# The order of TensorE's groups in a tile: keys and queries turned ahead of the convolved inputs

## The chip, the cores and the metric

The kernel runs on one core of a Trainium2 chip. The metric is the device time of one launch in microseconds (us). The engines are named as in the profile: PE is TensorE, PEld its weight loads, DVE is VectorE, ACT ScalarE, POOL GpSimd, SP SyncE.

## The reference

One layer of a hybrid encoder runs over a prompt of 1024 tokens and a sample of 64 tokens, all in float32. Each sequence passes two sub-layers:

```python
h = adaln(x, p['norm1_g'], sh1, sc1)
mix, st = token_mixers(h, p, conv_hist, ssm0, past)
x = x + g1[:, None, :] * mix
h2 = adaln(x, p['norm2_g'], sh2, sc2)
x = x + g2[:, None, :] * peer(h2, p['peer_wq'], p['peer_keys'], p['peer_u'], p['peer_v'])
```

`token_mixers` takes columns of one projection of h. A state-space mixer (SSD) convolves its columns over four tokens, and computes within a chunk `einsum(cb * decay, x * dt)` with a carried state. A forgetting attention (FoX, four heads of 64) takes normalised queries and keys, adds the cumulative log of a gate to the scores and runs a causal softmax; the sample also has 512 past tokens. A gated MLP mixes within 128 tokens. `peer` looks up, for each token, 8 heads times 16 experts out of 16384 and gathers a row of two tables for each.

## The kernel before, in words

The kernel has two blocks with a barrier between them. The first computes the first sub-layer in nine tiles: tile 0 is the sample (64 rows), tiles 1 to 8 the prompt, 128 rows each. The second computes `peer`; its GpSimd queue gathers 8 KB rows for each pair of token and expert.

Each engine runs its own list, and semaphores tie the lists together. The order within an engine is the order of the code, written out by hand in `tile(n)` of each engine. In a tile, PE projects h (L376, L388), sums the gate logs (L401, L402), and forms the decay exponents (L408). Then come the groups that this case is about:

- L413 turns five blocks of `xc`, the convolved and activated inputs, into banks 0 and 1, and L416 multiplies its B and C parts. The group waits for `conv` and signals `xtok_mm`.
- L422 and L425 turn `ka` and `qa`, the augmented keys and queries of four heads, into banks 2 and 3. In the profile they stand under L332, the line of the helper `turn`. They wait for `xbc_copied` and `k_aug` and signal `kT_mm` and `qT_mm`.
- L433 and L434 make the scores of the tile's own keys. They wait for `kT` and `qT`, ACT's copies of the two banks into `kc` and `qT` (L595, L597). They signal `own_scores`.
- L445 makes the scores against earlier keys, in up to two chunks of 512 for each head, HB(n) in number: none in tile 1, one in tiles 0 and 2 to 5, two in tiles 6 to 8. From the third on each waits until DVE has reduced the one two before it (`hist_max`), since two banks are used in turn.
- L452 to L454 make the SSD output and the state, and wait for `M` and `xde` from DVE. Then the queries are turned again with their maxima in them, scores are made by key (L472, L475), weighed (L483, L484), and the MLP mixed (L494), the mixture turned and projected out (L511).

DVE's list in the same stretch: L757 makes `k_aug` from the sums and L759 moves the carry. Then it waits for `xtok_mm` and copies the turned inputs (L763, L764), masks (L766), scales (L770, L773) and multiplies the decays (L777, signals `M`). Only behind that come the maxima of the own scores (L781, waits for `own_scores`) and of the history scores (L787), which let PE go on in L445.

ACT's list: the gelu (L585), two small exponentials (L587, L588), the exponentials of the decays into `E` (L592, waits for L408), the two copies L595 and L597.

Of the kernel before, what the change touches and what calls it, by code (L numbers as in the profile page):

```python
# [11 lines left out]
P = 128  # L12
# [6 lines left out]
H, HD, G, NS = 8, 64, 2, 64  # L19
# [54 lines left out]
def build(nc, a, o):  # L74


    with ExitStack() as ctx:
        sems = {}

        def sb(name, shape, dt=F32):  # L80
            return ctx.enter_context(nc.sbuf_tensor(name, shape, dt))

        def sem(name):
            if name not in sems:
                sems[name] = ctx.enter_context(nc.semaphore(name))
            return sems[name]

        bank = [ctx.enter_context(nc.psum_tensor(f"bank{i}", [P, 512], F32)) for i in range(8)]
# [3 lines left out]
        ident, ones, upto, after = (sb(n, [P, P]) for n in ("ident", "ones", "upto", "after"))  # L92
# [20 lines left out]
        def sa(name, shape, dt=F32):  # L113
            return PA.enter_context(nc.sbuf_tensor(name, shape, dt))

        with PA:
# [19 lines left out]
            xc = sa("xc", [P, NB, P])  # L136
# [170 lines left out]
            def _(pe):  # L307
# [23 lines left out]
                def turn(out, src, w):  # L331
                    return pe.transpose(out, src, ident[0:w, 0:w])  # L332
# [17 lines left out]
                for j in range(NPAST):  # L350
# [9 lines left out]
                    for h in range(FH):  # L360
                        mm = pe.transpose(bank[6][0:AUG, h * P:(h + 1) * P], ka[:, h, :], ident[:, :])
                    mm.then_inc(sem("past_turned"), 1)

                def tile(n):
                    T, HT, last = T_OF(n), HIST(n), n == NT
# [8 lines left out]
                    for b in range(NB):  # L374
                        for k in range(KD):
                            mm = pe.matmul(bank[2 + b // 4][:, (b % 4) * P:(b % 4) * P + T], win[:, k, b * P:(b + 1) * P], hT[:, k, 0:T],  # L376
                                           start=(k == 0), stop=(k == KD - 1))
# [8 lines left out]
                    for bk, col, w, name in ((7, C_VFD, N_VFD, "vfd_mm"), (5, C_QK, 512, "qk_mm"), (4, C_Z, 512, "z_mm"), (6, C_UM, 512, "um_mm")):  # L386
                        for k in range(KD):
                            mm = pe.matmul(bank[bk][0:T, 0:w], hT[:, k, 0:T], win[:, k, col:col + w], start=(k == 0), stop=(k == KD - 1))  # L388
# [18 lines left out]
                    for c in range(2 * T // P):  # L407
                        mm = pe.matmul(bank[4 + c][0:T, :], after[0:T, 0:T], segr[0:T, 512 * c:512 * c + 512], start=True, stop=True)  # L408
                    mm.then_inc(sem("seg"), 1)

                    pe.wait_ge(sem("conv"), n + 1)
                    for b in range(5):
                        mm = pe.transpose(bank[b // 3][0:T, (b % 3) * P:(b % 3) * P + P], xc[:, b, 0:T], ident[:, :])  # L413
                    for g in range(G):
                        r = slice(64 * g, 64 * g + 64)
                        mm = pe.matmul(bank[g][0:T, 3 * P:3 * P + T], xc[r, 4, 0:T], xc[r, 5, 0:T], start=True, stop=True)  # L416
                    mm.then_inc(sem("xtok_mm"), 1)

                    pe.wait_ge(sem("xbc_copied"), n + 1)
                    pe.wait_ge(sem("k_aug"), n + 1)  # L420
                    for h in range(FH):
                        mm = turn(bank[2][0:AUG, h * P:h * P + T], ka[0:T, h, :], T)  # L422
                    mm.then_inc(sem("kT_mm"), 1)
                    for h in range(FH):
                        mm = turn(bank[3][0:AUG, h * P:h * P + T], qa[0:T, h, :], T)  # L425
                    mm.then_inc(sem("qT_mm"), 1)

                    pe.wait_ge(sem("kT"), n + 1)
                    pe.wait_ge(sem("qT"), 2 * n + 1)
# [2 lines left out]
                    for h in range(FH):  # L432
                        pe.matmul(bank[2][0:T, h * P:h * P + T], qT[0:AUG, h, 0:T], kc[0:AUG, h, 0:T], start=True, stop=False)  # L433
                        mm = pe.matmul(bank[2][0:T, h * P:h * P + T], ident[0:T, 0:T], maskq[0:T, 0:T], start=False, stop=True)  # L434
# [16 lines left out]
                    for h in range(H):  # L451
                        mm = pe.matmul(bank[0][0:T, h * HD:(h + 1) * HD], E[0:T, h * T:(h + 1) * T], xdt[0:T, h * HD:(h + 1) * HD], start=True, stop=True)  # L452
# [4 lines left out]
                    for h in range(FH):  # L457
                        mm = turn(bank[3][0:AUG, h * P:h * P + T], qa[0:T, h, :], T)
# [34 lines left out]
                    for g in range(4):  # L493
                        mm = pe.matmul(bank[3][0:T, g * 64:g * 64 + 64], wsT[0:T, g, 0:T], vn[0:T, g * 64:g * 64 + 64], start=True, stop=True)  # L494
                    mm.then_inc(sem("mlp_mm"), 1)

                    for half, ready in enumerate(("mix_y", "fox_out")):
                        pe.wait_ge(sem(ready), n + 1)
                        for k in range(4):
                            mm = turn(bank[6 + half][:, k * P:k * P + T], mix[0:T, (4 * half + k) * P:(4 * half + k + 1) * P], T)  # L500
# [6 lines left out]
                    for half in range(2):  # L507
                        pe.wait_ge(sem("mixT"), 2 * n + half + 1)
                        for c in range(2):
                            for k in range(4 * half, 4 * half + 4):  # L510
                                mm = pe.matmul(bank[4 + c][0:T, :], mixT[:, k, 0:T], wout[:, k, 512 * c:512 * c + 512], start=(k == 0), stop=(k == KD - 1))  # L511
                    mm.then_inc(sem("out_mm"), 1)

                for n in range(NT + 1):
                    tile(n)
# [872 lines left out]
```

## Time and profile before

| | us |
|---|---|
| median of 3 runs | 3655.9 (3655.28 to 3656.31) |
| the profiled execution | 3655.63 |
| its span in the profile | 3653.9 |
| start of the second block on PE | 827.8 |
| PE busy | 3047.0 (83%) |
| DVE busy | 2164.6 (59%) |
| ACT busy | 1057.2 (29%) |
| mean granted TensorE clock | 0.965 |

The span runs from the first to the last instruction; the execution's own time also has what lies around it. The granted clock is 1 where PE runs at 2.4 GHz and 0.5 where it runs at 1.2 GHz. A mark in square brackets behind a row of the timeline is the time in which that engine stood idle before the instruction, and what released it.

### The profile page before, as it was taken

How to read it: one execution, taken by the hardware profiler on the slowest of the kernel's cores; microseconds unless marked ns; L12 is line 12 of the kernel's file. 1: busy time of each engine (PE TensorE's matmuls, PEld its weight loads, DVE VectorE, ACT ScalarE, POOL GpSimd, SP SyncE). 2: the span in 40 equal slices, each digit the busy share in tenths (PEclk: the TensorE clock that was granted, in tenths of full speed). 3: DMA queues.
4: the chain of work that ended last, by engine and by line, in shares of the span. 5: the costliest groups of instructions: out<-in, count | busy, mean ns of one | idle time of the engine just before them, and what ended most of it. 6: DMA issues, size and time to landing. Idle time of an engine off the chain costs nothing.

```text
span 3653.9 us, 29380 instructions
## 1 busy us (share of the span) xinstructions
PE 3047.0 (83%) x9023; PEld 1414.5 (39%) x9023; DVE 2164.6 (59%) x5159; ACT 1057.2 (29%) x3284; POOL 1442.7 (39%) x1185
## 2 busy tenths in 40 slices
PE   6999999997769977887897798788778878887777
PEld 4566666665213323332333333233233323332222
DVE  1334443335975875685577568657755865785444
ACT  1212222224232233222323322332232233223222
POOL 0000000002445554554554454545545554554553
PEclk6799999998979999999999999999999999999999
DMA  8410000034999999999999999999999999999998
GB/s 323 149 36 22 24 21 21 21 124 175 416 377 421 421 422 418 421 420 418 416 420 410 422 419 413 419 411 421 420 407 422 421 417 412 421 420 419 421 418 350
DMA packets 196495, 1219.15 MB, mean 334 GB/s; under 512 B 35696, under 2 KB 36656, under 8 KB 55792
## 3 DMA queue, kind: packets, MB, share of 16 engines
q0 software_dynamic: 156672, 1140.92, 75.5%
q1 hardware_dynamic: 39664, 76.34, 5.8%
q8 instruction: 71, 1.16, 0.1%
q14 instruction: 88, 0.72, 0.1%
HBM read 1205.68 MB, written 11.50 MB: 333 GB/s over the span
## 4 chain that ended last, share of the span: by engine, by line
DMA 45%; PE 9%; DVE 8%; issue 7%; ACT 5%; POOL 4%; POOLq 0%
DMA shared<-in_uv,eidx_even 23%; DMA shared<-in_uv,eidx_odd 21%; PE bank L991 8%; DVE shared L1293 5%; POOL shared L956 4%; ACT wt L1091 2%; ACT dg L1095 2%; ACT ge L1088 1%; PE bank L1003 0%; DVE ti L1176 0%; DVE shared L1211 0%; DVE shared L1208 0%; DVE shared L1178 0%; ACT L1063 0%; ACT L1061 0%
## 5 line engine op out<-in xcount | busy, mean ns | idle before, releaser
L991 PE MATMUL bank<-shared,dg 128*128 128x512 f32 (+1 forms) x4352 | 2004.8, 623 | 527.2 <-ACT dg L1095 527.2
L991 PEld LDWEIGHTS bank<-shared,dg 128*128 128x128 f32 (+1 forms) x4352 | 770.4, 191 | 1754.0 <-ACT dg L1095 951.2
L956 POOL DMA_INDIRECT shared<-in_uv,eidx_even x576 | 733.3, 1273 | 778.8 <-PE bank L991 649.7
L1293 DVE CUSTOM_DVE_ANT_0 shared<-shared,h_even 128x1024 f32<-128x1024 f32 x576 | 702.0, 1222 | 501.9 <-DMA shared<-in_uv,eidx_even 501.0
L956 POOL DMA_INDIRECT shared<-in_uv,eidx_odd x512 | 662.3, 1294 | 629.7 <-PE bank L991 541.1
L1293 DVE CUSTOM_DVE_ANT_0 shared<-shared,h_odd 128x1024 f32<-128x1024 f32 x512 | 625.3, 1222 | 422.6 <-DMA shared<-in_uv,eidx_odd 421.6
L1088 ACT ACTIVATE ge<-dots 128x2 f32<-128x2 f32 x544 | 110.6, 203 | 1879.1 <-DVE dots L1293 1879.0
L1095 ACT ACTIVATE dg<-ident,wt 128x128 f32<-128x128 f32 x1024 | 355.2, 394 | 16.7
L978 PE MATMUL bank<-wk,h2T 128*128 128x512 f32 x512 | 260.5, 595 | 0.0
L388 PE MATMUL bank<-shared,hT 128*128 128x512 f32 (+3 forms) x576 | 219.7, 541 | 0.0
L294 POOL TENSOR_SCALAR qr<-qs 128x8 f32<-128x8 f32 (+1 forms) x9 | 1.8, 197 | 413.4 <-DVE qs L741 413.4
L388 PEld LDWEIGHTS bank<-shared,hT 128*128 128x128 f32 (+1 forms) x576 | 105.3, 184 | 108.6 <-issue 102.5
L978 PEld LDWEIGHTS bank<-wk,h2T 128*128 128x128 f32 x512 | 96.0, 190 | 129.1 <-issue 129.1
L1091 ACT ACTIVATE wt<-ge,gk_even 128x1 f32<-128x1 f32 x576 | 138.3, 287 | 9.4
L511 PE MATMUL bank<-wout,pT 128*128 128x512 f32 (+1 forms) x288 | 126.9, 599 | 0.0
L1091 ACT ACTIVATE wt<-ge,gk_odd 128x1 f32<-128x1 f32 x512 | 122.9, 287 | 8.4
L376 PEld LDWEIGHTS bank<-hT,shared 128*128 128x128 f32 x864 | 107.5, 208 | 4.2 <-issue 4.2
L376 PE MATMUL bank<-hT,shared 128*128 128x128 f32 (+1 forms) x864 | 107.7, 291 | 0.0
L294 POOL TENSOR_SCALAR vr<-var 128x4 f32<-128x4 f32 (+1 forms) x9 | 1.8, 199 | 230.5 <-DVE var L803 230.5
L1293 DVE DVE_READ_ACCUMULATOR2_ANT dots<- 128x1 f32 x1088 | 89.5, 82 | 0.0
L845 DVE TENSOR_TENSOR mix<-bank,g1row 128x512 f32<-128x512 f32 (+1 forms) x18 | 11.6, 685 | 122.5 <-PE bank L511 122.5
L511 PEld LDWEIGHTS bank<-wout,pT 128*128 128x128 f32 (+1 forms) x288 | 52.9, 187 | 67.6 <-issue 67.4
(291 smaller groups left out, 2038.6 us busy)
## 6 DMA issues: line engine op xcount, KB each, us to landing
wout<-in_w_ada SPq DMA_DIRECT2D x10, 2048.0 KB, 10.9
shared<-in_w_in SPq DMA_DIRECT2D x1, 10288.0 KB, 34.7
shared<-in_uv,eidx_even POOLq DMA_INDIRECT x576, 12.5
shared<-in_uv,eidx_odd POOLq DMA_INDIRECT x512, 12.5
kh<-in_w_ada SPq DMA_DIRECT2D x2, 2048.0 KB, 13.5
wout<-in_w_out SPq DMA_DIRECT2D x1, 4096.0 KB, 13.1
xn<-in_x_prompt SPq DMA_DIRECT2D x8, 512.0 KB, 5.3
xt<-in_x_prompt SPq DMA_DIRECT2D x8, 512.0 KB, 4.5
```

The source lines that it names most:

```text
L294: then(pool.tensor_scalar(out, src, 1.0 / mean_of, EPS, ALU.mult, ALU.add))
L376: mm = pe.matmul(bank[2 + b // 4][:, (b % 4) * P:(b % 4) * P + T], win[:, k, b * P:(b + 1) * P], hT[:, k, 0:T], start=(k == 0), stop=(k == ...
L388: mm = pe.matmul(bank[bk][0:T, 0:w], hT[:, k, 0:T], win[:, k, col:col + w], start=(k == 0), stop=(k == KD - 1))
L511: mm = pe.matmul(bank[4 + c][0:T, :], mixT[:, k, 0:T], wout[:, k, 512 * c:512 * c + 512], start=(k == 0), stop=(k == KD - 1))
L845: ins = dve.tensor_tensor(mix[0:T, 512 * c:512 * c + 512], bank[4 + c][0:T, :], g1row[0:T, ci, 512 * c:512 * c + 512], ALU.mult)
L956: pool.indirect_dma_start(ring[:, k % RING, :], None, a["uv"], bass.IndirectOffsetOnAxis(flat(eidxs[n % 2][:, :, :])[:, k:k + 1], 0)).then ...
L978: mm = pe.matmul(bank[2 + c][:, :], h2T[:, k, 0:P], wk[:, k, 512 * c:512 * c + 512], start=(k == 0), stop=(k == KD - 1))
L991: mm = pe.matmul(bank[SUM_BANK(n) + c][at:at + T, :], dg[:, k % RING, 0:T], ring[:, k % RING, DM + 512 * c:DM + 512 * c + 512], start=(k = ...
L1088: own.mark(act.activation(ge[:, ks[0]:ks[-1] + 1], dots[:, ks[0]:ks[-1] + 1], ACT.Gelu_apprx_tanh))
L1091: ins = act.activation(wt[:, k:k + 1], ge[:, k:k + 1], ACT.Copy, scale=gates[:, k:k + 1])
L1095: act.activation(dg[:, k % RING, 0:T], token[:, 0:T], ACT.Copy, scale=wt[:, k:k + 1]).then_inc(sem("dg"), 1)
L1293: ins = dve.tensor_tensor_reduce(ring[:, sl, 0:DM], ring[:, sl, 0:DM], h2s[n % 2][:, :], 1.0, 0.0, ALU.mult, ALU.add, dots[:, k:k + 1])
```

## The change

The group of L413 to L416, with its wait for `conv` and its signal, moves behind the turns of keys and queries. All instructions, operands, banks and semaphores stay as they are, and so do the lists of the other engines.

```diff
--- before.py
+++ after.py
@@ -408,14 +408,6 @@
                         mm = pe.matmul(bank[4 + c][0:T, :], after[0:T, 0:T], segr[0:T, 512 * c:512 * c + 512], start=True, stop=True)
                     mm.then_inc(sem("seg"), 1)
 
-                    pe.wait_ge(sem("conv"), n + 1)
-                    for b in range(5):
-                        mm = pe.transpose(bank[b // 3][0:T, (b % 3) * P:(b % 3) * P + P], xc[:, b, 0:T], ident[:, :])
-                    for g in range(G):
-                        r = slice(64 * g, 64 * g + 64)
-                        mm = pe.matmul(bank[g][0:T, 3 * P:3 * P + T], xc[r, 4, 0:T], xc[r, 5, 0:T], start=True, stop=True)
-                    mm.then_inc(sem("xtok_mm"), 1)
-
                     pe.wait_ge(sem("xbc_copied"), n + 1)
                     pe.wait_ge(sem("k_aug"), n + 1)
                     for h in range(FH):
@@ -424,6 +416,14 @@
                     for h in range(FH):
                         mm = turn(bank[3][0:AUG, h * P:h * P + T], qa[0:T, h, :], T)
                     mm.then_inc(sem("qT_mm"), 1)
+
+                    pe.wait_ge(sem("conv"), n + 1)
+                    for b in range(5):
+                        mm = pe.transpose(bank[b // 3][0:T, (b % 3) * P:(b % 3) * P + P], xc[:, b, 0:T], ident[:, :])
+                    for g in range(G):
+                        r = slice(64 * g, 64 * g + 64)
+                        mm = pe.matmul(bank[g][0:T, 3 * P:3 * P + T], xc[r, 4, 0:T], xc[r, 5, 0:T], start=True, stop=True)
+                    mm.then_inc(sem("xtok_mm"), 1)
 
                     pe.wait_ge(sem("kT"), n + 1)
                     pe.wait_ge(sem("qT"), 2 * n + 1)
```

## Rows read from the trace of the kernel before

**Rows 1.** The page's row of DMA shares, in tenths, 40 slices of the span.
```profile
DMA  8410000034999999999999999999999999999998
```

**Rows 2.** Waits of DVE, 115 to 830 us: us in total, times, longest us.
```profile
DVE xtok L763 <- PE bank L416: 21.0, 9, 2.4
...
DVE mh L781 <- PE bank L434: 1.8, 1, 1.8
```

**Rows 3.** Waits of PE over the same stretch.
```profile
PE bank L433 <- ACT kc L595: 6.3, 8, 0.8
...
PE bank L445 <- DVE mh L787: 5.1, 10, 0.9
```

**Rows 4.** Timeline of tile 8: start us, us, instruction, count, idle time before it.
```profile
766.29 1.96 PE L408 MATMUL bank<-pT,after 128*128 128x512 f32 x4
766.48 0.17 DVE L757 SCALAR_TENSOR_TENSOR ka<-bank,fcar 128x4 f32<-128x4 f32 x1 [8.35 <-PE bank L402]
...
768.09 0.71 PE L413 MATMUL bank<-ident,xc 128*128 128x128 f32 x5
...
768.29 1.09 ACT L592 ACTIVATE E<-bank 128x512 f32<-128x512 f32 x2
...
769.15 0.68 PE L332 MATMUL bank<-ident,ka 128*97 128x128 f32 x4
769.27 0.56 DVE L763 COPY xtok<-bank 128x384 f32<-128x384 f32 x1 [2.44 <-PE bank L416]
...
769.67 0.60 PE L332 MATMUL bank<-ident,qa 128*97 128x128 f32 x4
...
769.87 0.60 ACT L595 ACTIVATE kc<-bank 97x512 f32<-97x512 f32 x1 [0.49 <-PE bank L332]
...
771.05 0.46 PE L433 MATMUL bank<-kc,qT 97*128 97x128 f32 x2 [0.78 <-ACT kc L595]
...
772.91 1.67 PE L445 MATMUL bank<-kh,qT 97*128 97x512 f32 x4
...
773.37 0.69 DVE L781 TENSOR_REDUCE mh<-bank 128x4 f32<-128x512 f32 x1
...
774.09 1.16 DVE L787 TENSOR_REDUCE mh<-bank 128x1 f32<-128x512 f32 x2
...
774.84 5.59 PE L445 MATMUL bank<-kh,qT 97*128 97x512 f32 x12 [0.26 <-DVE mh L787]
```

**Rows 5.** Timeline of tile 1 (first two rows) and of tile 2.
```profile
236.52 1.97 PE L452 MATMUL bank<-xdt,E 128*128 128x64 f32 x16 [0.75 <-DVE E L777]
...
246.99 1.97 PE L494 MATMUL bank<-vn,wsT 128*128 128x64 f32 x8 [1.66 <-DVE vn L827]
...
309.71 0.71 PE L445 MATMUL bank<-kh,qT 97*128 97x128 f32 x4 [0.92 <-DVE mh L787]
...
321.53 1.10 PE L494 MATMUL bank<-vn,wsT 128*128 128x64 f32 x8 [0.94 <-DVE vn L827]
```

**Rows 6.** Timeline of tile 0.
```profile
143.59 0.88 PE L332 MATMUL bank<-ident,ka 64*97 64x64 f32 x4
...
144.27 0.85 PE L332 MATMUL bank<-ident,qa 64*97 64x64 f32 x4
144.50 0.38 ACT L595 ACTIVATE kc<-bank 97x256 f32<-97x256 f32 x1 [0.17 <-PE bank L332]
...
145.16 0.38 ACT L597 ACTIVATE qT<-bank 97x256 f32<-97x256 f32 x1 [0.27 <-PE bank L332]
...
148.99 0.42 DVE L781 TENSOR_REDUCE mh<-bank 64x4 f32<-64x256 f32 x1 [1.80 <-PE bank L434]
```

**Rows 7.** Windows: us, busy us (count) by engine, PEclk, DMA share, GB/s.
```profile
246.10:252.80 6.70, 5.81 (x25) 5.51 (x26) 4.11 (x11) 1.20 (x3) 0.00 (x0) 0.50 0.00 1
...
768.00:803.30 35.30, 32.21 (x226) 26.18 (x225) 18.82 (x39) 9.54 (x23) 1.96 (x4) 1.00 0.66 271
...
898.00:901.40 3.40, 2.71 (x8) 0.43 (x4) 2.14 (x5) 0.08 (x1) 0.94 (x1) 0.50 1.01 424
```

## The prediction

> **What bounds the kernel now.** I read the page's row of DMA shares first [rows 1]. The last three quarters of the span have the DMA engines at work in nine tenths of the time: there the second block gathers table rows, and its pace is the memory's. The change lies in the first quarter, where the DMA row, after the loads of the start, is at 0: no transfer sets the pace. The second block's PE work waits for the end of the first, and nothing in it can give back time, since the transfers fill it. So a microsecond lost or won in a tile of the first block should reach the end whole; there are nine tiles, numbered 0 (64 rows) to 8.
>
> Next I read the waits of DVE and of PE over the first block [rows 2, 3]. DVE waits for the PE group that the change moves back, L413 to L416, in all nine tiles, 21.0 us in total, and for the scores (L781) in one tile alone. PE waits for ACT's copies of the turned keys and queries in eight tiles (0.8 us at most) and for DVE's reductions over the history scores, L787, ten times.
>
> Then the timeline of tile 8 [rows 4] shows which of the two ends last. L763 starts at 769.27, when L416 ends, after 2.44 us of idle DVE. From there to L781 at 773.37 and L787 at 774.09 DVE never pauses; the rows carry no idle mark. PE, which had waited 0.78 us for ACT and then done the scores, comes to the third history product (the second L445 row, 774.84) and waits 0.26 us for L787. So the chain that sets the tile is: L408, L413 to L416 on PE, then DVE from L763 to the first L787, then PE's L445. The wait for ACT in front of L433 is real, but behind it PE runs into DVE, so it costs nothing.
>
> **The change, part by part.** It removes and adds no instruction and no transfer; each wait stands with its group. PE's order was L408, transposes of xc (A), turns of ka and qa (B), scores; it becomes L408, B, A, scores.
>
> Length of A on PE: first L413 at 768.09 to first turn of ka at 769.15, so 1.06 us. Length of B: the turns of ka start at 769.15 and those of qa at 769.67, so 0.52 for four, 1.04 for eight [rows 4].
>
> B's waits hold nothing up: its last one, on k_aug, is answered by L757, which ends at 766.65, while L408 keeps PE until 768.09. Were it late, A and then all of DVE's chain would queue behind it.
>
> *Gain on PE.* B now ends before A starts, so ACT may copy sooner. But ACT does the exponentials of L592 first, 768.29 to 769.38. The kc copy started at 769.87 and can now start at about 769.40; L433, which started at 771.05, then starts at 770.58: 0.47 us sooner. A ends at 770.19, so it doesn't stop this.
>
> *Loss on DVE.* L416 ends 1.04 us later, so L763 starts at 770.31 and L781 at 774.41. DVE had idle time only in front of L763 and has none behind it to absorb this. The first L787 ends 1.04 later, and so does PE's wait at the third history product. The 0.47 us that PE gained turns into a longer wait there: 0.26 + 0.47 + 1.04 = 1.77 us of idle PE in tile 8. From there PE's order carries the delay on: y, state, second turn, keys, output. The copies, means and powers of DVE, ACT and POOL behind it start from PE's results and slide with them.
>
> *Other tiles.* Tiles 2 to 7 have the same pattern; the longest wait at L445 is 0.92, in tile 2 [rows 5], and becomes 0.92 + 1.51 = 2.43. Tile 1 has no history; there PE waits 0.75 us for L777 before L452, and L777 is on the same DVE chain, so that becomes 2.26. Each loses 1.04. Eight tiles: 8.3 us. The bound from below for one tile is 0 (were DVE's chain covered), from above 1.06.
>
> *Tile 0* differs [rows 6]. DVE waited 1.80 us at L781 for the scores. The turns take 0.68 per four there (143.59 to 144.27), 1.36 in all, less than 1.80, so DVE is still covered. PE gets the idle 0.17 and 0.27 us before ACT's copies back: -0.4 us, at worst 0.
>
> Sum of the order alone: 8.3 - 0.4 = 7.9 us.
>
> **The clock.** The granted clock is 1.00 (2.4 GHz) in the sparse part of tile 8 and likewise of tiles 2 to 7 [rows 7], but 0.50 (1.2 GHz) from 246.1 to 252.8 in tile 1. Ahead of that fall PE did short products and then stood still 1.66 us for L827 [rows 5]. The waits of 0.92 and 0.94 in tile 2 were followed by no fall. The change makes eight waits of some 1.6 to 2.4 us, as long as or longer than the one that went with a fall.
>
> Price of a fall: the eight matmuls of L494 take 1.97 us at 0.50 and 1.10 at 1.00 [rows 5], so 0.44 of PE's busy time at half clock is lost. The fall of tile 1 has 5.81 us of busy PE, 2.6 us lost. The shortest fall I found lasts 3.4 us (898.0 to 901.4) [rows 7]; filled to the same share that is 1.3 us. I take the mean, 1.95 (an estimate). Number of falls: between none and eight, so 0 to 20.8 us. I take three, those of tiles 1 to 3, because there among the longest and the products on both sides of it are short, which is what the one fall seen is nearest to; in tiles 4 to 8 products of 384 or 512 columns stand around it. That is 5.8 us.
>
> The Trainium skill speaks against this change here: "TensorE: Matmul & The Clock Gate", in the section on a second failure mode by cycling PSUM banks, tells of a kernel in which PE's small pauses between groups of matmuls made the clock swing between its two levels, with throughput lost each time. By that rule every one of the eight tiles would fall, which is the third case below; the trace agrees for tile 1's 1.66 us and not for the waits under 1 us.
>
> Total: 7.9 + 5.8 = 13.7 us on the profiled execution's 3655.63, which is 3669.3. That execution lies 0.3 us under the median of 3655.9, so the forecast is 3669.6.
>
> **The rivals.**
> (a) Likeliest, 0.50: order alone plus falls in two to five tiles, 7.9 + 2.6 to 7.9 + 9.8 us: 3666.4 to 3673.6.
> (b) No extra fall, 0.28: the waits are longer, yet PE works continuously for 1.8 us ahead of each (771.05 to 772.91 in tile 8), unlike in tile 1. Then 3655.9 + 7.9 = 3663.8; with errors of a tenth of a microsecond a tile, 3663 to 3665.
> (c) Falls in all eight tiles, 0.12: 8 times 1.3 to 2.6 on top, 3674.2 to 3684.6.
> (d) Not slower, 0.08: DVE's chain isn't what releases PE, because its wait at L763 is slack. Then L433's earlier start counts, 0.47 times 9: 4.2 us less, 3651.7. Against it is that L781 has idle time before it in one tile alone, tile 0 [rows 2, 6], and that PE waits for L787 behind it. It would decide only if DVE had over 1.04 us idle between L763 and L787, as tile 0 has.
> (e) Faster beyond that, 0.02: the shift moves the falls of tiles 0 and 1 away. Tile 0's long one (0.68 us for four turns shows half speed) and tile 1's 2.6 us would have to vanish with no new one.
>
> A measurement of this kernel tells from no change what is over 0.2%, 7.3 us, so the border is 3663.2. Of (b) a quarter lies under it. Slower: 0.50 + 0.12 + 0.21 = 0.83; same: 0.08 + 0.07 = 0.15; faster 0.02. The range leaves out (d), (e) and the upper half of (c): 3662.5 to 3681.
>
> **What the profile after would show.** DVE's wait at L763 rises from 2.44 to 3.48 us a tile, 21.0 to about 30 in total. PE's wait at L433 falls from 0.78 to about 0.4. PE's wait for L787 grows from 5.1 to about 15 us over seven tiles, and in tile 1 that for L777 from 0.75 to 2.26. The second block starts 8 us later without falls, 14 with three. The granted clock is 0.50 somewhere between the longer wait and L511 in tiles that fell; a fall shows in L494 at 1.97 instead of 1.10. I'm wrong if L787's wait grows by only 0.5 a tile, if the clock stays at 1.00 in tiles 1 to 3, or if it falls in the last tiles too.

## The result, and the profile after

The changed kernel takes 3681.93 us (median of 4 runs, 3679.0 to 3687.46) against 3655.59 us for the kernel before beside it (4 runs, 3654.92 to 3656.31). The ratio is 1.0074 (95% interval 1.0061 to 1.0088): 26.3 us slower. The four runs spread over 8.5 us. Those of the kernel before spread over 1.4 here, but its 20 to 27 runs beside the experiments over 4.7 to 6.7, so the wider spread isn't shown to come from the change. The profiled execution is the fastest of the four, 3679.0 us, with a span of 3677.3.

PE's waits in the changed kernel over the first block, 115 to 850 us (total, times, longest), answer to [rows 3]:

```profile
PE bank L445 <- DVE mh L787: 14.9, 10, 2.4
...
PE bank L433 <- issue: 2.8, 8, 0.4
PE bank L452 <- DVE E L777: 2.2, 1, 2.2
```

The wait for DVE in front of L445 went from 5.1 to 14.9 us, that in front of L433 from 6.3, for ACT, to 2.8, which the profile now puts down to "issue" (nothing that it shows was waited for) and no longer to ACT, and L452 in tile 1 from 0.75 to 2.2. DVE's wait for the moved group, which now ends with L425 in the new line numbers, answers to [rows 2]:

```profile
DVE xtok L763 <- PE bank L425: 29.2, 9, 3.3
```

It rose from 21.0 to 29.2. The timeline of tile 8 in the changed kernel answers to [rows 4]; L422 is what L413 was:

```profile
792.53 0.60 PE L332 MATMUL bank<-ident,ka 128*97 128x128 f32 x4
...
792.73 1.09 ACT L592 ACTIVATE E<-bank 128x512 f32<-128x512 f32 x2
...
792.97 0.60 PE L332 MATMUL bank<-ident,qa 128*97 128x128 f32 x4
...
793.40 0.71 PE L422 MATMUL bank<-ident,xc 128*128 128x128 f32 x5
793.70 0.60 ACT L595 ACTIVATE kc<-bank 97x512 f32<-97x512 f32 x1
...
794.58 0.56 DVE L763 COPY xtok<-bank 128x384 f32<-128x384 f32 x1 [3.31 <-PE bank L425]
...
794.89 0.46 PE L433 MATMUL bank<-kc,qT 97*128 97x128 f32 x2 [0.35 <-issue]
...
796.75 1.67 PE L445 MATMUL bank<-kh,qT 97*128 97x512 f32 x4
...
798.69 0.69 DVE L781 TENSOR_REDUCE mh<-bank 128x4 f32<-128x512 f32 x1
...
800.15 1.12 PE L445 MATMUL bank<-kh,qT 97*128 97x512 f32 x2 [1.74 <-DVE mh L787]
```

The keys and queries start at 792.53 and 792.97, the inputs at 793.40: 0.44 us for four turns, 0.87 for eight. L763 starts at 794.58, 3.85 us after this tile's L408 (790.73), where it was 2.98 (769.27 less 766.29): 0.87 us later. L433 starts 0.35 us behind the inputs, and 4.16 us after L408, where it was 4.76: 0.60 us sooner. DVE comes to L781 at 798.69, long after PE was done with the scores, and PE waits 1.74 us for it, where it waited 0.26: 1.48 more, the 0.87 and the 0.60.

Then the granted clock. Windows of the changed kernel (length, busy time of PE, PEld, DVE, ACT and POOL, clock, DMA share, GB/s); they answer to [rows 7]:

```profile
239.70:243.10 3.40, 3.40 (x8) 1.68 (x6) 1.39 (x3) 0.00 (x0) 1.21 (x2) 0.50 0.00 0
249.90:253.20 3.30, 3.30 (x18) 3.30 (x18) 1.69 (x5) 0.60 (x1) 0.00 (x0) 0.50 0.00 0
325.00:328.40 3.40, 3.40 (x17) 3.31 (x16) 2.38 (x8) 0.79 (x2) 0.00 (x0) 0.50 0.02 5
386.50:396.60 10.10, 9.61 (x28) 6.79 (x28) 5.03 (x13) 0.45 (x1) 1.21 (x2) 0.50 0.00 0
622.10:635.60 13.50, 12.46 (x33) 7.64 (x33) 6.00 (x15) 0.60 (x1) 1.21 (x2) 0.50 0.00 0
710.70:724.30 13.60, 13.35 (x32) 8.12 (x32) 5.82 (x15) 0.00 (x0) 1.21 (x2) 0.50 0.00 0
458.00:485.00 27.00, 23.81 (x166) 19.39 (x165) 18.13 (x40) 10.50 (x25) 2.71 (x6) 1.00 0.00 1
```

The first six are all stretches at 0.50 between tile 1 and the end of tile 8's work. The first two belong to tile 1 and take the place of its one fall of 6.8 us. The others are new and lie in tiles 2, 3, 6 and 7. The last row is the sparse part of tile 4, at 1.00. Tiles 5 and 8 didn't fall either. How a fall starts in tile 6, where PE's waits are those in front of the third and the fifth history product:

```profile
619.97 1.35 PE L445 MATMUL bank<-kh,qT 97*128 97x512 f32 x4 [2.16 <-DVE mh L787]
621.88 2.46 PE L445 MATMUL bank<-kh,qT 97*128 97x512 f32 x4 [0.56 <-DVE mh L787]
```

After the wait of 2.16 us PE makes a pair of products at full clock, then come 0.56 us of waiting, and at about 622.0 the clock is at half. The second row's two products take 2.46 us where the first's take 1.35. In tiles 3 and 7 it is the same: the clock falls at 386.4 and 710.7, right behind the waits of 2.11 and 1.95 us for L787. Tile 2 is different:

```profile
312.00 0.71 PE L445 MATMUL bank<-kh,qT 97*128 97x128 f32 x4 [2.39 <-DVE mh L787]
...
323.83 1.10 PE L494 MATMUL bank<-vn,wsT 128*128 128x64 f32 x8 [0.94 <-DVE vn L827]
```

Its wait of 2.39 us, the longest of all, has no fall behind it. The fall at 325.0 comes 13 us later, 1.2 us behind the wait of 0.94 us for L827, which the kernel before has too, without a fall.

The share of each tile in the loss is read by L408's start. The table gives, for each tile, how much longer it lasts than before, from its L408 to the next tile's L408 (tile 8: to its own L511). It is worked out from the timelines of the profiled executions. The kernels are those of the experiments below: `fill` and `late` by their names there, `t458` and `t367` with the changed order in those tiles alone, `dve041` and `dve137` with one and three extra copies on DVE, `m678` and `mb678` with L777 moved (changed and old order), `bfill` with PE's work in tile 1's wait, and `best` with all gains.

| kernel | 1 | 2 | 3 | 4 | 5 | 6 | 7 | 8 |
|---|---|---|---|---|---|---|---|---|
| changed | 1.37 | 2.11 | 5.54 | 0.87 | 0.87 | 6.68 | 6.94 | 0.87 |
| fill | -1.81 | 2.09 | 0.88 | 0.89 | 0.88 | 0.88 | 0.89 | 0.88 |
| late | -0.30 | 0.87 | 0.88 | 0.89 | 0.88 | 0.88 | 0.89 | 0.88 |
| t458 | -0.01 | 0.00 | 0.02 | 4.21 | 5.89 | 0.01 | 0.01 | 0.88 |
| t367 | -0.03 | 0.01 | 5.56 | 0.02 | -0.01 | 6.60 | 0.89 | 0.36 |
| dve041 | 0.86 | 0.33 | 0.34 | 0.35 | 0.33 | 0.34 | 0.34 | 0.34 |
| dve137 | 2.83 | 4.45 | 2.80 | 4.46 | 1.13 | 1.15 | 6.96 | 2.78 |
| m678 | -0.03 | 0.02 | 0.01 | 0.01 | 0.00 | -0.31 | -0.32 | -0.31 |
| mb678 | -0.03 | 0.01 | 0.02 | 0.01 | 0.00 | -0.05 | -0.05 | -0.05 |
| bfill | -2.41 | 0.01 | 0.01 | 0.02 | 0.00 | 0.01 | 0.01 | 0.02 |
| best | -2.42 | 0.01 | 0.01 | 0.01 | 0.00 | -0.32 | -0.31 | -0.33 |

In the changed kernel each tile loses 0.87 us, and the five that fell lose more: 0.50, 1.24, 4.67, 5.81 and 6.07 above it, 18.3 us together. Of these, 16.6 us are those of tiles 3, 6 and 7, behind the longer waits. Eight times 0.87 is 7.0. The sum, 25.3 us, is how much later PE begins the second block (853.07 against 827.80). The span grew by 23.4; the second block gave 1.9 us back in this execution. The table leaves out what lies ahead of the tiles: L408 of tile 0 starts at 141.7 in the trace of before and at 142.0 to 146.6 in the others, though nothing was changed ahead of it. So a single time can't be split to the microsecond by tiles.

### The profile page after: what moved, and what is told of

Same layout as the page of the kernel before. It is cut to its first block, busy times and chain, and to the rows that moved or that the text cites. A ratio compares the mean times of both kernels' runs of the same rounds, so it can differ in the third digit from the quotient of the medians.

```text
span 3677.3 us, 29380 instructions
## 1 busy us (share of the span) xinstructions
PE 3065.1 (83%) x9023; PEld 1424.8 (39%) x9023; DVE 2164.8 (59%) x5159; ACT 1056.2 (29%) x3284; POOL 1436.0 (39%) x1185
## 4 chain that ended last, share of the span: by engine, by line
DMA 45%; PE 10%; DVE 7%; issue 7%; ACT 5%; POOL 3%; POOLq 0%
DMA shared<-in_uv,eidx_even 23%; DMA shared<-in_uv,eidx_odd 22%; PE bank L991 8%; DVE shared L1293 5%; POOL shared L956 3%; ACT wt L1091 2%; ACT dg L1095 1%; ACT ge L1088 1%; PE bank L1003 1%; PE bank L1015 0%; DVE ti L1176 0%; PE bank L964 0%; DVE shared L1178 0%; DVE bp L1176 0%; PE bank L978 0%
## 5 line engine op out<-in xcount | busy, mean ns | idle before, releaser
L956 POOL DMA_INDIRECT shared<-in_uv,eidx_odd x512 | 654.8, 1279 | 637.7 <-PE bank L991 552.2
L511 PE MATMUL bank<-wout,pT 128*128 128x512 f32 (+1 forms) x288 | 127.2, 600 | 0.0
L511 PEld LDWEIGHTS bank<-wout,pT 128*128 128x128 f32 (+1 forms) x288 | 53.0, 187 | 67.7 <-issue 67.6
## 6 DMA issues: line engine op xcount, KB each, us to landing
kh<-in_w_ada SPq DMA_DIRECT2D x2, 2048.0 KB, 13.7
```

Source lines behind the costliest of these rows:

```text
L956: pool.indirect_dma_start(ring[:, k % RING, :], None, a["uv"], bass.IndirectOffsetOnAxis(flat(eidxs[n % 2][:, :, :])[:, k:k + 1], 0)).then ...
```

## The experiments

The kernel before was timed again beside each of them; its time is the one behind "against".

**Fill: PE works in the wait.**

```diff
+                    def filler(count):
+                        for _ in range(count):
+                            pe.matmul(bank[3][:, :], ident[:, :], g1row[:, 0, 0:512], start=True, stop=True)
...
+                            if i == 2 and not FIRST(n):
+                                filler(2)
                             if i >= 2:
                                 pe.wait_ge(sem("hist_max"), HIST_BEFORE(n) + i - 1)
...
+                    if HB(n) == 0:
+                        filler(2)
                     pe.wait_ge(sem("M"), n + 1)
```

> The changed order in all tiles, and in tiles 1 to 8 PE does two extra 128x512 products (into bank 3, which nobody reads until it is written again) in the wait for DVE: ahead of the third history product, or in tile 1 ahead of the wait for M. They change no result. One takes about 0.86 us by the L388 rows (15 passes in 6.6 us), so two fill 1.7 of the 1.6 to 2.4 us. Theory (clock): the longer waits of PE let its granted clock fall, and most of the loss is work at half clock behind them. Then the falls in tiles 2, 3, 6 and 7 go, the shift of the order stays at 0.87 us a tile, and the time is 3655.6 + 7 to 8, 3662 to 3664 us, with a spread of runs near 1 us. Rival (waiting): the loss is the waiting itself, passed on from engine to engine: then the extra products gain nothing and the time stays at 3680 or goes up by what doesn't fit into the wait, to 3682. Rival (load): more PE work heats the engine into lower clock, more falls, 3690.

3660.46 us (11 runs, 3656.31 to 3663.74) against 3656.43, ratio 1.0013 (1.0004 to 1.0022). PE's wait in front of the history products, and windows over the sparse parts of tiles 2, 3, 6 and 7:

```profile
PE bank L451 <- DVE mh L795: 3.6, 8, 0.7
```

```profile
306.00:330.00 24.00, 21.64 (x116) 16.11 (x116) 15.48 (x36) 7.65 (x21) 2.70 (x6) 0.93 0.00 1
375.00:400.00 25.00, 23.08 (x154) 18.47 (x153) 17.39 (x41) 10.06 (x25) 2.70 (x6) 1.00 0.00 1
605.00:640.00 35.00, 32.16 (x212) 25.19 (x211) 19.56 (x44) 11.88 (x32) 2.70 (x6) 1.00 0.00 1
690.00:725.00 35.00, 32.81 (x214) 25.81 (x215) 20.10 (x44) 10.98 (x27) 2.70 (x6) 1.00 0.00 1
```

The clock stays at 1.00 in tiles 3, 6 and 7, and each tile but 1 and 2 loses 0.88, the order's price alone. Only tile 2 has a fall, of 3.4 us at 322.0, behind the same wait of 0.9 us for vn as in the changed kernel (L494, here L502), and it costs 1.2 us as there. So this fall isn't the work of the longer wait for L787, which is filled here. Useless work on PE takes off 22 of the 26 us; the rival, that waiting itself is passed on, falls, and so does the one that more work on PE brings more falls. The time is 1.5 us and more under what was expected; in the trace tile 1 is without its old fall and 1.81 us shorter, though its wait of 1.66 us for vn still stands. The runs spread over 7.4 us, where 1 was expected.

**Late: DVE and PE are both late.**

```diff
+                    pe.wait_ge(sem("xbc_copied"), n + 1)
+                    pe.wait_ge(sem("k_aug"), n + 1)
+                    for h in range(FH):
+                        turn(bank[2][0:AUG, h * P:h * P + T], ka[0:T, h, :], T)
+                    for h in range(FH):
+                        turn(bank[3][0:AUG, h * P:h * P + T], qa[0:T, h, :], T)
+
                     pe.wait_ge(sem("conv"), n + 1)
```

> The order of before, with the eight turns of ka and qa done twice: once unused, ahead of the turns of xc, and once in their place. L763 is late as in the changed order (0.87 us a tile), but PE is late as well, so that its wait for DVE in front of the third history product stays at 0.3 to 0.9 us. Theory (clock falls come from the longer wait): no new fall, 8 times 0.87 and 1.4 in tile 0, 3664 us. Rival (falls come from the denser row of turns ahead, or from a later DVE): falls as in the changed kernel and 3680 us or more.

3665.78 us (9 runs, 3661.82 to 3670.27) against 3656.43, ratio 1.0026 (1.0016 to 1.0035): 9.4 us more, 8.4 expected. PE's wait for DVE is what it was:

```profile
PE bank L452 <- DVE mh L794: 5.2, 10, 0.9
```

In the table every tile from 2 on loses 0.87 to 0.89 and none falls anew; tile 1's fall is at another place and shorter. So in this trace neither the row of turns nor the late L763 brings the clock down.

**Tiles 4, 5 and 8 alone, and tiles 3, 6 and 7 alone.** Both blocks of PE's list became functions, called in the changed order in three tiles:

```diff
+                    for part in (keys_turned, inputs_turned) if n in (4, 5, 8) else (inputs_turned, keys_turned):
+                        part()
```

> The changed order in tiles 4, 5 and 8 alone, where the trace of the changed kernel has no fall of the clock. Theory (the cost of a tile is 0.87 us of order, and a fall where the wait lets it happen): 3 times 0.87, 3658.2 us if these tiles are safe in every run, up to 3664 if one of them falls in some runs. Rival (every tile costs the same, a ninth of 26 us each): 3655.6 + 8.8, 3664.4 in every run.

> The changed order in tiles 3, 6 and 7 alone, the three that lost 4.7, 5.8 and 6.1 us in the trace of the changed kernel. Theory (falls): 3655.6 + 16 to 20, 3672 to 3675 us, with a spread of several us between runs, since it depends on the moment whether a tile falls. Rival (every tile costs the same): 3664.4, as with tiles 4, 5 and 8.

Tiles 4, 5 and 8: 3668.22 us (6 runs, 3665.25 to 3670.18) against 3656.43, ratio 1.0032 (1.0020 to 1.0044). Tiles 3, 6 and 7: 3669.44 us (5 runs, 3667.97 to 3676.08), ratio 1.0042 (1.0028 to 1.0055). That is 11.8 and 13.0 us. Together it is 24.8, near the 26.3 of the whole, but these are six of the eight tiles, each kernel with falls of its own, so the nearness isn't a proof. Both expectations missed: tiles 4 and 5 weren't safe, and tiles 3, 6 and 7 cost less than the 16 to 20 us given. The falls of tiles 4 and 5, in the first kernel's windows:

```profile
461.50:468.10 6.60, 6.60 (x21) 4.48 (x21) 3.32 (x9) 0.00 (x0) 1.21 (x2) 0.50 0.00 0
539.90:550.10 10.20, 10.20 (x28) 6.40 (x26) 4.59 (x12) 0.00 (x0) 1.21 (x2) 0.50 0.00 0
```

Those of tiles 3 and 6 in the second:

```profile
382.80:393.00 10.20, 9.76 (x28) 6.94 (x28) 5.10 (x14) 0.12 (x1) 1.21 (x2) 0.50 0.00 0
615.00:628.50 13.50, 12.79 (x31) 8.03 (x32) 5.02 (x15) 0.00 (x0) 1.21 (x2) 0.50 0.00 0
```

In each execution two of the three changed tiles fell, and tile 7, which had lost the most in the changed kernel, didn't. Tile 5 fell behind a wait of 1.53 us, where in the changed kernel it had one of 1.52 and no fall; tile 7 had 1.96 us and no fall, where it had 1.95 and fell. Whether a tile falls differs between executions, and the trace of the changed kernel showed one draw. Tile 8 fell in neither trace of the changed order. A changed tile that falls lost 3.3 to 5.7 us above its 0.87. Unchanged tiles lost nothing, but for 0.36 us in tile 8 of the second kernel, where a fall began at 816.3, just behind a wait of 1.08 us in front of the last turns ahead of L511; the kernel before has this wait too, without a fall. By time alone the two kernels can't tell falls from an equal price per tile; the table does, since changed tiles without a fall lose 0.87.

**DVE later by extra copies, PE's order untouched.** With three copies, and with one:

```diff
+                    if not smp:
+                        dve.tensor_copy(xde[0:T, 0:384], bank[0][0:T, 0:384])
+                        for c in range(2):
+                            dve.tensor_copy(xdt[0:T, 256 * c:256 * c + 256], bank[1][0:T, 0:256])
                     dve.tensor_copy(xtok[0:T, 0:384], bank[0][0:T, 0:384])
```

> PE's order of before; in tiles 1 to 8 DVE makes three extra copies (384, 256 and 256 columns, into tiles that are written again before they are read) ahead of L763, 0.55 + 0.41 + 0.41 = 1.37 us by the rows of L763 and L764. PE's wait for DVE grows by as much as in the changed kernel (1.34 us), with no turn moved. Theory (a longer wait of PE, whatever makes it, delays the tile and lets the clock fall): 8 times 1.37 = 11 us of delay and falls in most tiles for 14 to 20 us more, 3681 to 3687 us. Rival (the falls come from the new row of turns on PE): 11 us alone, 3667.5 us.

> As the kernel with three extra copies, but with one of 0.41 us in tiles 1 to 8. PE's wait for DVE grows from 0.3 to 0.9 us to 0.7 to 1.3 us, less than the 1.66 us that went with the fall in tile 1. Theory: 8 times 0.41 = 3.3 us of delay and few or no falls, 3659.8 us, up to 3665. If the loss grows in proportion to the wait (rival), it is 0.3 of the loss with 1.37 us, 3664 to 3665.

Three copies: 3681.21 us (5 runs, 3672.31 to 3683.59) against 3655.99, ratio 1.0066 (1.0052 to 1.0079), 25.2 us more. The timeline of tile 7 (the copies are L764 and L766, the first real one L767) and three of its falls:

```profile
701.97 0.56 DVE L764 COPY xde<-bank 128x384 f32<-128x384 f32 x1 [2.44 <-PE bank L416]
...
702.44 0.75 DVE L766 COPY xdt<-bank 128x256 f32<-128x256 f32 x2
...
703.11 0.55 DVE L767 COPY xtok<-bank 128x384 f32<-128x384 f32 x1
...
708.67 3.99 PE L445 MATMUL bank<-kh,qT 97*128 97x512 f32 x6 [1.61 <-DVE mh L791]
```

```profile
313.80:320.60 6.80, 6.80 (x23) 5.29 (x24) 3.31 (x11) 0.00 (x0) 1.21 (x2) 0.50 0.01 2
467.40:474.20 6.80, 6.80 (x22) 4.89 (x21) 3.58 (x10) 0.00 (x0) 1.21 (x2) 0.50 0.00 0
709.80:723.40 13.60, 13.56 (x32) 7.83 (x32) 6.24 (x15) 0.00 (x0) 1.21 (x2) 0.50 0.00 0
```

The copies overlap at their ends and cost 1.14 us a tile (701.97 to 703.11), not 1.37. That makes 9.1 us; the other 16 are falls, in tiles whose turns stand as they did. Tiles 1, 2, 3, 4, 7 and 8 fell behind waits of 1.39 to 2.05 us; tile 5, with 1.18, and tile 6, with 1.82, didn't. One copy: 3659.39 us (11 runs, 3657.13 to 3669.35), ratio 1.0011 (1.0002 to 1.0020), 3.4 us more. Each tile from 2 on loses 0.34, and none of them falls, with waits up to 1.3 us. Tile 1 does: behind a wait of 1.11 us in front of L452 comes a fall that the kernel before doesn't have, and with the shorter one behind it (251.0) the tile loses 0.5 us more than the order's 0.34, as tile 1 of the changed kernel did:

```profile
PE bank L452 <- DVE E L779: 1.1, 1, 1.1
```

```profile
240.80:244.10 3.30, 3.30 (x7) 1.49 (x6) 1.21 (x3) 0.00 (x0) 1.21 (x2) 0.50 0.00 0
```

A third of the wait brought an eighth of the loss, so it isn't proportional: the shorter waits were followed by a fall in one tile of eight, those with three copies in six. A length of wait below which no fall comes isn't shown. One of the 11 runs took 3669.35, so there may be more falls now and then here too; that stays open.

**DVE's queue shortened, with the changed order and with the old one.** The changed order in tiles 6 to 8, and there:

```diff
+                            if HB(n) == 2 and i == 1:
+                                masked(0)
+                            if HB(n) == 2 and i == 3:
+                                masked(1).then_inc(sem("M"), 1)
```

behind the reduction of L787, where `masked(g)` is the body of L777, which is left out ahead of L781 in these tiles.

> The changed order in tiles 6, 7 and 8 alone; there DVE does the two products of L777 (signal M) after the second and fourth reduction of the history scores, where it has idle time of 0.9 to 1.0 us, instead of ahead of L781. So DVE reaches L781 1.29 us sooner, and PE's wait for it is shorter. Theory (DVE's queue in front of L781 turns the moved group into PE's wait): the first reduction ends 0.3 to 0.4 us before that of the kernel before, no fall in these tiles, 3655 to 3656 us. Rival (the late xtok_mm costs whatever DVE does behind it): 3 times 0.87 and falls in tiles 6 and 7, 3668 us.

> The late halves of L777 in tiles 6 to 8 with PE's order of before. It tells whether the changed order is worth anything once DVE is out of the way. DVE reaches L781 at once when the scores are done, so by the trace of before PE's third history product comes about 0.3 us sooner in each of the three: shift -0.3 us a tile and 3655 us, the same as with the changed order within 0.3 us. If the changed order's earlier L433 (0.47 us) counts, this kernel is 1.0 to 1.4 us slower than the one with it in place, and its shift is 0 a tile.

With the changed order: 3653.25 us (11 runs, 3651.96 to 3655.43) against 3655.99, ratio 0.9992 (0.9983 to 1.0001). With the old order: 3655.77 us (11 runs, 3650.8 to 3658.51) against 3655.66, ratio 0.9999 (0.9990 to 1.0008). The timelines of tile 8, changed order first:

```profile
771.14 0.56 DVE L768 COPY xtok<-bank 128x384 f32<-128x384 f32 x1 [3.31 <-PE bank L417]
...
771.44 0.46 PE L438 MATMUL bank<-kc,qT 97*128 97x128 f32 x2 [0.35 <-issue]
...
773.31 0.69 DVE L778 TENSOR_TENSOR xde<-xdt,E 128x512 f32<-128x512 f32 x1
...
774.04 0.69 DVE L789 TENSOR_REDUCE mh<-bank 128x4 f32<-128x512 f32 x1
...
775.51 3.04 PE L450 MATMUL bank<-kh,qT 97*128 97x512 f32 x6 [0.54 <-DVE mh L795]
775.84 0.68 DVE L782 TENSOR_TENSOR E<-E,cbm 128x512 f32<-128x512 f32 x1
```

```profile
772.82 0.46 PE L438 MATMUL bank<-kc,qT 97*128 97x128 f32 x2 [0.79 <-ACT kc L600]
...
774.95 0.69 DVE L789 TENSOR_REDUCE mh<-bank 128x4 f32<-128x512 f32 x1 [1.05 <-PE bank L439]
...
776.56 1.77 PE L450 MATMUL bank<-kh,qT 97*128 97x512 f32 x4 [0.21 <-DVE mh L795]
```

In the first L763 (here L768) is as late as in the changed kernel, with 3.31 us of idle DVE before it, and no tile falls or loses: each gains 0.31 or 0.32. DVE goes from L773 (here L778) straight to the maxima (L789), and the halves of L777 lie in its later idle time (L782, at 775.84). In the second DVE waits 1.05 us for the scores, and a tile gains 0.05, not the 0.3 expected. So once DVE's queue is out of the way the changed order is worth 0.27 us a tile, of the 0.60 us by which L433 is early; the other 0.33 go into PE's wait for the maxima, 0.54 for 0.21 us. The times of both kernels lie within the uncertainty of before, so this is shown by the traces alone. The median of the first is 2.7 us under before, where its trace gives 0.9; the rest isn't explained.

**Before with work in tile 1's wait, and all gains together.**

```diff
+                    for _ in range((0, 2, 1)[n] if n < 3 else 0):
+                        pe.matmul(bank[3][:, :], ident[:, :], g1row[:, 0, 0:512], start=True, stop=True)
                     pe.wait_ge(sem("vn"), n + 1)
```

> The order of before, with extra 128x512 products into bank 3 on PE in front of its wait for vn: two in tile 1 (about 1.7 us, where it stood 1.66 us) and one in tile 2 (0.86 of 0.94 us). They change no result. Theory (the wait lets the clock fall and PE's work keeps it): the fall at 246 us goes or becomes shorter, 1 to 2.6 us less, 3653 to 3655 us against 3656 of before beside it. Rival (extra work is only extra): 3656 to 3657 us.

> Both gains together: the changed order with the late halves of L777 in tiles 6 to 8 (0.32 us a tile in its trace), and the extra products ahead of the wait for vn in tiles 1 and 2 (2.4 us in its trace). If they add up: 3656 - 1.0 - 2.4, 3652.5 us. If the split only gave what shorter waits for the clock gave, about 3653.5, as each alone.

Alone: 3653.84 us (11 runs, 3649.45 to 3657.95) against 3655.99, ratio 0.9995 (0.9986 to 1.0004). Its timeline in tile 1:

```profile
246.68 1.93 PE L493 MATMUL bank<-g1row,ident 128*128 128x512 f32 x4
...
248.50 1.11 PE L496 MATMUL bank<-vn,wsT 128*128 128x64 f32 x8
```

The wait of 1.66 us is filled, L494 (here L496) takes 1.11 instead of 1.97 us, and the tile is 2.41 us shorter. Where that wait stands, nine traces of ten have a fall at it, the tenth (`fill`) has none; in the two with the products in it there is none. So the work on PE is the likely cause, but the tile also goes without the fall by itself, and by time it isn't settled that this kernel is faster. Together with the halves of L777: 3656.0 us (11 runs, 3650.83 to 3656.84) against 3655.66, ratio 0.9999 (0.9990 to 1.0008). In its trace, of an execution of 3652.89 us, tile 1 is 2.42 us shorter and tiles 6 to 8 are 0.31 us shorter each; the median shows none of it, against the 3652.5 expected. Whether it is faster than the kernel before isn't settled: the runs of either kernel spread over 5.5 to 6 us.

## Why the prediction was wrong

The direction was right, and the median lies 0.9 us above the range; the profiled execution, 3679.0, lies inside it.

- *Which chain sets the tile.* Right. L433 started sooner, and all of it went into PE's wait for L787; the kernels with L777 moved show it from the other side.
- *Price of the order.* Forecast 1.04 us a tile, measured 0.87: when the turns come first, four take 0.44 us and not 0.52. Eight tiles: 7.0 for 8.3.
- *The longer waits.* Forecast 2.43 in tile 2, 2.26 in tile 1, 1.77 in tile 8; measured 2.39, 2.22 and 1.74. Total 14.9, about 15 forecast. That they fit so well is partly luck: L433 came 0.60 us sooner and not 0.47, DVE 0.87 later and not 1.04, and the two errors cancel in the sum.
- *Tile 0* didn't lose, as said; from its L408 to tile 1's it gained 0.3 us. The reading behind the 0.4 forecast was wrong: the marks of 0.17 and 0.27 us are idle time of ACT and not of PE, whose own wait in front of L433 was 0.56.
- *The clock.* This is the step that failed: "three" falls at "1.95" us, 5.8 in all. Measured: 18.3 us in five tiles of the profiled execution. Behind the longer waits in tiles 3, 6 and 7 there were three falls, as many as forecast, but they cost 4.67, 5.81 and 6.07 us, 5.5 on the mean; the price per fall was nearly three times too small. The share of PE's busy time that a fall costs was right: 6.07 of 13.35 us busy is 0.45, with 0.44 forecast. What was too small is the length, taken from the 6.8 and 3.4 us of the falls at hand; these three lasted 10.2 to 13.7 us. In tile 1 the dense products of L511 came 6 us after the fall began; the falls of tiles 3, 6 and 7 began among the history products, with L452 to L454 and their waits ahead, and ended about where the scores by key begin (L472). That this is why they lasted was not tried apart.
- *Where falls come.* The reason for taking tiles 1 to 3 alone was wrong: tiles 4 to 7, with wide products around the wait, fell in one trace or another, and so did tile 8 with the extra copies. The falls in late tiles are what the prediction itself named as a sign of being wrong. Tile 2's own fall was behind another, old wait. And the one fall at hand was read as following 1.66 us of standing still: that wait runs from 245.33 to 246.99, and the clock fell at 246.1, when PE had stood for 0.8 us.
- *The third case*, falls in all eight tiles, had the mechanism nearest to the truth, but its price per fall was the same short one. The rule cited with it (Trainium skill, "TensorE: Matmul & The Clock Gate", the section on a second failure mode) has the trace's agreement in kind: pauses of PE between groups of products were followed by swings of its clock between the two levels, and throughput was lost. Here the pauses ahead of the five tiles' falls were 0.94 to 2.22 us, and the swings cost 18.3 us, against 7.0 for the order. The trace adds that it didn't take place in every tile.

## What to carry to other kernels

Before an engine's groups are reordered, ask which engine's queue the late group heads: filling a visible wait of 0.78 us cost 0.87 us here, since DVE was the one that PE met next. A wait of TensorE of the length made here, in a stretch of short products, had half clock behind it in 14 of 22 places, for up to 13.7 us; so allow for falls as long as the sparse stretch behind it, and not only as short as the ones seen elsewhere in the kernel. Where such a wait can't be avoided, products that nobody reads can hold the clock: they took 22 of 26 us off.

## What the runs showed of the hardware that was not expected

- The changed order and the three copies made 22 waits of 1.18 to 2.39 us, counted over four traces. In 14 of them the granted clock fell to 0.50 during the wait or within 2.3 us after it, in 8 it didn't, and the length alone doesn't tell which: 1.53 us with a fall and 1.52 without in tile 5, 2.39 without in tile 2. In the traces of the seven kernels without these waits no fall began at these places.
- The falls seen in tiles 1 to 8 last 3.4, 6.8, 10.2 or 13.7 us.
- A fall costs 0.36 to 0.49 of its length (1.24 of 3.4, 4.67 of 10.2, 5.81 and 6.07 of 13.7 us in the changed kernel; 3.31 of 6.8 us in tile 2 with three copies).
- Three DVE copies in a row, 0.55, 0.41 and 0.41 us long by their rows, delayed the next by 1.14 us and not by 1.37.
